# Moving selections, lower halves and scatters in the gate stage of a PEER encoder block

**Profiler page.** The page is one execution under the profiler, slowest core; times in us unless marked ns, Lnnn a source line. Parts: engine busy times, 40 slices in busy tenths (PEclk is TensorE's granted clock), DMA queues, the critical chain, the costliest instruction groups (busy, mean ns, idle before and its releaser), DMA issues.

```text
span 1558.7 us, 20955 instructions
## 1 busy us (share of the span) xinstructions
PE 1500.1 (96%) x7484; PEld 1313.8 (84%) x7484; DVE 1227.6 (79%) x2144; ACT 767.2 (49%) x1427; POOL 687.5 (44%) x400
## 2 busy tenths in 40 slices
PE   6999989999998989999999899999999999999996
PEld 5877747799998988999999788888888888888885
DVE  7569987587999957977775488887888878898885
ACT  3559990323324456877773444444444433444442
POOL 4843244474468677887688032222222221211100
PEclk9999999999999999999999999999999999999999
DMA  7527310333334768999999998989999889999971
GB/s 272 176 88 238 120 38 7 122 129 121 110 88 137 248 202 259 283 257 298 280 305 339 362 372 330 359 337 356 338 352 344 328 328 379 381 391 392 387 264 70
DMA packets 150982, 396.98 MB, mean 255 GB/s; under 512 B 29408, under 2 KB 70752, under 8 KB 134496
## 3 DMA queue, kind: packets, MB, share of 16 engines
q1 hardware_dynamic: 87520, 246.58, 43.1%
q0 software_dynamic: 36864, 134.30, 26.4%
q10 hardware_dynamic: 26496, 14.78, 3.3%
HBM read 349.40 MB, written 46.20 MB: 254 GB/s over the span
## 4 chain that ended last, share of the span: by engine, by line
PE 76%; DVE 10%; POOL 4%; DMA 3%; ACT 3%; issue 3%; DVEq 0%; POOLq 0%; ACTq 0%; SPq 0%
PE bank L1817 33%; PE bank L994 26%; PE bank L826 6%; PE bank L1445 5%; PE bank L1685 3%; POOL gate_matrix L286 3%; PE bank L881 2%; DMA u_raw<-in_peer_u_turned 2%; DVE xc L723 1%; DMA gate_matrix<-gate_values,gate_cells 1%; PE bank L1433 1%; POOL rms L526 1%; DVE hit_late L1077 1%; POOL gathered L1158 1%; DMA gathered<-in_peer_rows,expert_rows 1%
## 5 line engine op out<-in xcount | busy, mean ns | idle before, releaser
L1158 POOL DMA_INDIRECT gathered<-in_peer_rows,expert_rows x128 | 188.6, 1473 | 494.2 <-DVE gather_sum L1196 483.2
L994 PE MATMUL bank<-xhi,ut_hi 128*128 128x384 f32 x1024 | 350.6, 342 | 12.6 <-POOL ut_lo L1021 6.5
L994 PE MATMUL bank<-xhi,ut_lo 128*128 128x384 f32 x1024 | 345.0, 337 | 0.0
L994 PE MATMUL bank<-xlo,ut_hi 128*128 128x384 f32 x1024 | 344.2, 336 | 0.0
L286 POOL DMA_INDIRECT gate_matrix<-gate_values,gate_cells x128 | 249.6, 1950 | 70.4 <-issue 35.0
L1857 ACT ACTIVATE v_hi<-gate_rows_then_feed 128x1024 fp32r<-128x1024 f32 x128 | 135.7, 1061 | 225.7 <-PE bank L1817 217.2
L1817 PE MATMUL bank<-v_hi,w_hi 128*128 128x512 f32 x760 | 234.8, 390 | 2.4 <-DVE w_lo L1921 2.3
L1817 PE MATMUL bank<-v_hi,w_lo 128*128 128x512 f32 x760 | 234.4, 390 | 0.0
L1817 PE MATMUL bank<-v_lo,w_hi 128*128 128x512 f32 x760 | 234.4, 389 | 0.0
L994 PEld LDWEIGHTS bank<-xhi,ut_hi 128*128 128x128 f32 x1024 | 194.0, 189 | 17.8 <-POOL ut_lo L1021 8.6
L994 PEld LDWEIGHTS bank<-xlo,ut_hi 128*128 128x128 f32 x1024 | 193.9, 189 | 1.8
(11 more groups left out here) (250 smaller groups left out, 2386.4 us busy)
## 6 DMA issues: line engine op xcount, KB each, us to landing
u_raw<-in_peer_u_turned SPq DMA_DIRECT2D x128, 512.0 KB
gate_rows_then_feed<-in_peer_rows SPq DMA_DIRECT2D x128, 512.0 KB
gate_rows_then_feed<-gate_matrix SPq DMA_DIRECT2D x64, 384.0 KB
activations<-gel SPq DMA_DIRECT2D x48, 384.0 KB
acts_in<-activations SPq DMA_DIRECT2D x48, 384.0 KB
u_raw<-in_w_in_chunks SPq DMA_DIRECT2D x28, 512.0 KB, 4.2
gate_matrix<-gate_zeros SPq DMA_DIRECT2D x8, 1024.0 KB, 7.7
gate_rows_then_feed<-in_peer_wq_chunks SPq DMA_DIRECT2D x16, 512.0 KB, 4.5
```

Of the source, the lines that this page charges most:

```text
L994: ins = self.nc.tensor.matmul(self.bank[b + r % 2][:, 0:DTOK], u[r % 2][:, k, :], x[:, k, 0:DTOK], start=(i == 0), stop=(i == 3 * KD - 1))
L1158: self.nc.gpsimd.indirect_dma_start(out=self.tile[q % RING][:, :], out_offset=None, in_=self.table, in_offset=bass.IndirectOffsetOnAxis(ap ...
```

**Timings so far.**

| what | value |
|---|---|
| time, 3 runs | 1562.07 us median, 1558.25 to 1562.52 |
| span of the profiled execution | 1558.7 us |
| TensorE busy | 1500.1 us, 96% |
| VectorE busy | 1227.6 us, 79% |
| ScalarE busy | 767.2 us, 49% |
| GpSimd busy | 687.5 us, 44% |
| lower half of U on GpSimd (L1021) | 27 times, mean 2539 ns |
| lower half of U on VectorE (L1028) | 101 times, mean 1225 ns |
| one scatter (L286, GpSimd) | 128 times, mean 1950 ns |
| one gather (L1158, GpSimd) | 128 times, mean 1473 ns |
| TensorE idle before products (L994) | 12.6 us, of them 6.5 until L1021 |

**Reference program.**

```python
q = (xt @ w_q).reshape(t, PEER_HEADS, 2, PEER_HALF)            # 8 heads, two halves of 128
s1 = einsum("thd,kd->thk", q[:, :, 0], k1); s2 = einsum("thd,kd->thk", q[:, :, 1], k2)
v1, i1 = lax.top_k(s1, 16); v2, i2 = lax.top_k(s2, 16)
cand_s = v1[..., :, None] + v2[..., None, :]
top_s, pos = lax.top_k(cand_s, 16); idx = i1 * 128 + i2 at pos  # of 16384 experts
g = softmax(top_s)
act = gelu(einsum("cd,ced->ce", xb, u_tab[idx]))
y = einsum("ce,ced->cd", g * act, v_tab[idx])
```

**Change tried.** VectorE makes every lower half in the gate steps (GpSimd made those of steps 0 to 6). The parts of the selections of blocks 2, 3 and 0 are spread over steps 0 to 15. Scatters begin in query step 10 instead of 13 and go at one a step there, then two, then one, and at 1.75 a gate step. Gathers begin at step 10 instead of 6, with more steps that use two gathered operations.

```diff
@@ -64,12 +64,12 @@
 PAIRS = KEYS // 2
 GROUPS = P // NT
 HALF_GROUPS = GROUPS // 2
-BY_POOL = 7
-SELECT_AT = {ST: (0, 0, 0, 0, 1, 1, 1, 1), DT: (2, 2, 3, 3, 4, 4, 5, 5), 0: tuple(range(7, 15)),
+SELECT_AT = {ST: (0, 1, 1, 1, 2, 2, 2, 3), DT: (4, 5, 5, 6, 7, 7, 8, 9), 0: (10, 11, 11, 12, 13, 13, 14, 15),
              1: tuple(range(28, 36))}
-TURN_AT = {15: 0, 36: 1}
-HOT_AT, HOT_STEPS = 16, 46
-FIRST_GATHER = 6
+TURN_AT = {16: 0, 36: 1}
+HOT_AT, HOT_STEPS = 17, 45
+FIRST_GATHER = 10
+FIRST_SCATTER = 10
 
 
 def far_plan():
@@ -77,19 +77,19 @@
     done, plan = 0, [0]
     for m in range(MADE):
         s = m - BY_QUERIES
-        if not (s < FIRST_GATHER + 2 or 28 <= s < 36 and s % 2 or s in (13, 71, 73, 75)):
-            done += 2 if 15 < s < 28 and s % 3 == 0 and done % 2 else 1
+        if not (s < FIRST_GATHER + 2 or 28 <= s < 36 and s % 2 or s in (71, 73, 75)):
+            done += 2 if (16 < s < 28 and s % 3 != 1 or s > 36 and s % 6 == 0) and done % 2 else 1
         plan.append(done)
     return plan
 
 
 def scatters(m):
 
-    if m < QC - 3:
+    if m < FIRST_SCATTER:
         return 0
-    if m < QC or m >= BY_QUERIES + BY_POOL:
-        return 1 if m >= QC and m % 6 == 0 else 2
-    return 1
+    if m < QC - 3 or QC <= m < BY_QUERIES or m > BY_QUERIES and m % 4 == 0:
+        return 1
+    return 2
 
 
 SCATTERED_BY = [min(SLOTS, sum(scatters(e) for e in range(m))) for m in range(MADE + 1)]
@@ -1614,10 +1614,9 @@
                 s = m - BY_QUERIES
                 for n in groups_in(s):
                     one_hots(n)
-                if s == BY_POOL:
+                if s == 0:
                     eng.wait_ge(acts.lo_ready, m + 1)
-                if s >= BY_POOL:
-                    acts.lower_by_vector(eng, m + 1, m + 1)
+                acts.lower_by_vector(eng, m + 1, m + 1)
                 for tb, at in SELECT_AT.items():
                     for part in range(len(at)):
                         if at[part] == s:
@@ -1628,8 +1627,6 @@
         def gpsimd(eng):
             for s in range(STEPS):
                 m = BY_QUERIES + s
-                if s < BY_POOL:
-                    acts.lower(eng, m + 1, m + 1)
                 ahead = [any(k % TOPK == 0 for k in range(SCATTERED_BY[e], SCATTERED_BY[e + 1])) and FIRST_GATHER < e - BY_QUERIES < STEPS - 1
                          for e in (m - 1, m)]
                 for q in range(started_by(s - 1 + ahead[0]), started_by(s + ahead[1])):
```

**Effect.** Run time went up by 0.51%.

The changed kernel takes 1569.97 us (median of 8 runs, 1564.59 to 1573.63), the kernel before 1561.71 us in the same comparison (8 runs, 1558.25 to 1563.63). The ratio is 1.0051 with a 95% interval of 1.0035 to 1.0067: it became slower by half a per cent, about 8 us. The profiled execution of the changed kernel spans 1567.1 us, 8.4 us more than the 1558.7 us of before.

A forecast was written before the change was run, and what follows sets the result against it. TensorE was taken to bound the kernel, needing lower halves of U made just before each product. From 1562 us, 21 us lost at query step 10 and 9 us won back in the gate stage gave 1574 us, range 1565 to 1583.

The forecast's parts named there:

- The step that named the place: Query step 10: listing by 418 to 422, one scatter about 2.0 us, lower half 2.4 us, so TensorE starts near 424.
- The size of the loss: Query step 10: about 19 us lost by TensorE's late start, and an estimated 2 us more at a fallen clock.
- The forecast's own two moments: Start of TensorE's product of query step 10: near 424 us after the change instead of 403.87 before.
- The size of the gain: Gate stage: the spreading wins back 8 to 9 of about 13 us lost; VectorE takes seven more halves of 1.2 us.
- The 13 us: Gate stage before the change: about 13 us lost to lower halves, selections and scatters that crowd.
- the three stretches of 30 us: Gate stage before the change: they hold 141, 143 and 150 matmuls, where 30 us hold 172.
- The rival: Listing by about 412 and no gate stage loss any more, giving about 1560 us; chance of faster 0.07.

**Why the prediction was right.**

The kernel was forecast slower, at 1574 us in a range of 1565 to 1583, and it takes 1569.97 us.

**The main cause.** The change starts the scatters in query step 10, three steps earlier. The first scatter waits until VectorE has listed the cells, and GpSimd works in order, so the lower half of U that TensorE needs for its product of step 10 waits behind it. GpSimd stood idle for 27.1 us, TensorE for 17.5 us, and the product after it took 6.61 us in place of 4.19, at a fallen clock: 19.9 us in all. With the scatters of the query steps put back and all else of the change kept, the kernel took 1550.5 us and the 17.5 us were gone. With three early scatters put into the old kernel and nothing else, the same 17.5 us appeared and it took 1577.2 us. With the first scatter in step 11, TensorE waited 7.4 us there and the kernel took 1556.2 us. So of the possible causes (the wait, the work of the scatters, contention) only the wait fits: moving the same kind of scatter by one step of 10.55 us took 10.1 us off the idle time.

**The step that named the place.** The forecast put the restart of TensorE near 424 us, from the listing by 418 to 422, one scatter of 2.0 us and one half of 2.4 us. In the trace the scatter starts at 419.68, the half ends at 423.87 and the product starts at 423.91. The forecast also said that VectorE would list sooner with GpSimd idle: one operation of the listing fell from 2278 to 194 ns.

**The size of the loss.** Forecast 19 us of idle time and 2 us of a fallen clock; measured 17.5 and 2.4. The forecast's own two moments, 424 and 403.87 us, lie 20.1 us apart and not 19, so its sum was a good 1 us short there. That the restart came at 424 all the same is partly luck, as two misses cancelled: the steps before it stood 2.5 us later in that run than in the run that was read, and the listing came sooner than forecast, because three operations of VectorE and not only the one named shrank beside an idle GpSimd, by 6.3 us together (from 2.74, 2.35 and 2.28 us to 0.69, 0.22 and 0.19).

**The size of the gain.** Forecast 9 us won back in the gate stage, which was to lose 13 us; this is the term that was sized too small. With the early scatters taken out, the rest of the change brings 10.3 us (ratio 0.9934, interval 0.9910 to 0.9957). In the profiled runs before and after, the steps from the lost time to the first output matmul of the expert stage gave back about 15 us, and 12.9 of them also come back without the early scatters. The 13 us were TensorE's idle time in the three stretches of 30 us that the forecast read; by the missing matmuls that it counted there (82 at 0.175 us) they would be 14.3. Up to the expert stage TensorE's waits were 21.4 us before, and without that of step 10 they were 10.3 after; and the forecast counted nothing for the clock, which was 0.94, 0.92 and 0.91 in the three stretches before and 1.00 after. The forecast held back because seven more lower halves of 1.2 us would press on VectorE. They did not, by the trace: before, TensorE waited 5.5 us for GpSimd's halves in the gate steps and 6.1 us for VectorE's; after, it waited for VectorE's alone, 6.7 us. Spreading the selections and delaying the gathers alone, with GpSimd's halves kept, took 1553.7 us, so these two brought most of the gain. One reason can be read in the trace: VectorE waited 19.3 us for gathered rows before and 7.6 us after, and in the chain of waits of the kernel before (start us, us, what), 8.0 us for gathered rows stand straight ahead of one-hot products:

```profile
587.71 8.03 DMA gathered<-in_peer_rows,expert_rows
...
599.51 2.08 PE bank L1685 x8
```

For such products TensorE waited 9.8 us before and 3.6 us after. That the gathers are the reason is read from the chain and not shown by a run of its own: the spread and the later gathers were not tried apart.

**The rival.** The way in which the time could have ended on the other side, a listing by about 412 us and a gate stage with no loss at all, did not come: the listing ended at about 418.8 us, and TensorE still waits 10.3 us in the gate stage. By the forecast's own figures it would have given 1563 to 1564 us rather than 1560: a restart at 416.4 is 12.5 us later than 403.87, and with 2 us of a fallen clock that stands against 13 us won back.

**What to carry to other kernels.**

Before an instruction with a wait is moved up in an engine's program, look at what stands behind it on that engine and who needs that: here one scatter, moved up by three steps, cost 20 us of the bounding engine, although a scatter itself takes about 1.9 us and GpSimd had time to spare (it was busy for 44% of the span before). Compare the moment at which the awaited signal comes with the moment at which the next consumer needs what is held back; both stand in the trace of the kernel before. And a change of several parts can hide a good part behind a bad one: without the early scatters, this change is a gain of 10.3 us.

**What the runs showed of the hardware.**

- **The length of the idle time did not decide what the fallen clock cost.** After 17.5 us without work, TensorE's 24 matmuls took 6.61 us in the changed kernel and 7.28 us in the kernel before with three early scatters; after 7.4 us without work, with the first scatter one step later, they took 7.14 us. They take 4.19 us at a granted clock of 1.00, so the cost was 2.4 to 3.1 us: the two executions with the same idle time lie 0.7 us apart, and the one with the shorter idle time lies between them. In the first of these the matmuls of 384 columns began 0.32 us apart (424.40, then 424.72), which is 384 columns at the lower level of 1.2 GHz. The Trainium skill, "TensorE: Matmul & The Clock Gate", "What's actually happening", says that this clock gate was only ever seen at a half and at the full rate; these rows agree, with 0.32 us a matmul at the lower level and 4.19 / 24 = 0.17 us at the higher.
- **VectorE's small operations grow beside a working GpSimd.** Before, the product that writes the gate values took 2.35 us and the conversion of the cells 2.28 us while GpSimd subtracted halves; with GpSimd waiting, they took 0.22 and 0.19 us, and with the scatters of the query steps put back the conversion took 2.28 us again. In the kernel before the product ended at 419.49 us (417.14 + 2.35), just after this subtraction of GpSimd, which ended at 419.41:

```profile
417.03 2.38 POOL L1021 TENSOR_TENSOR ut_lo<-u_raw,ut_hi 128x1024 fp32r<-128x1024 f32 x1 [5.83 <-ACT ut_hi L1004]
```

The Trainium skill, "SBUF — State Buffer", "Who interferes with whom", says that some VectorE operations, among them those with two inputs in SBUF, and a GpSimd operation that reads SBUF block each other for a whole instruction. The durations agree: 2.28 and 2.35 us are close to the 2.38 us of one GpSimd subtraction.
